# The last feature tile of an input projection moved behind the pair units, in two halves

### Which function is being tuned?

```python
for i in range(DEPTH):                      # 2
    a = rmsnorm(h, w['norm_mix'][i])
    zaq, zaf, zai, zag, zbqkv, zbg, zbb, zba, zc, zd = split_in(a @ w['w_in'][i])
    oA, sa = mixer_hgrn2(zaq, zaf, zai, zag, ...)
    oB, sb, bb = mixer_gdn(zbqkv, zbg, zbb, zba, ...)   # zbg gates the output of this mixer
    ...
    h = h + mix @ w['w_out'][i]
    h = h + peer(rmsnorm(h, w['norm_ffn'][i]), ...)
    ...

def mixer_gdn(zqkv, zg, zb, za, ...):
    qkv, new_buf = causal_dwconv(zqkv, buf, conv_w)
    q, k, v = split(silu(qkv))
    q = l2norm(q) * B_DK ** -0.5            # needs the sums of squares
    k = l2norm(k)
    loga = -exp(a_log) * softplus(za + dt_bias)
    o, S = gdn_chunked(q, k, v, sigmoid(zb), loga, S0)
    return rmsnorm(o, norm_w) * silu(zg), S, new_buf
```

### What does the change do?

The last feature tile no longer runs before units 12 and 13. Its first half runs behind unit 15, its second half behind the first state step, ahead of the sums of squares; ScalarE copies it out later to match. The squares `SQX` and the log-gate rows `LB` leave the buffer of the projection's input, which is still read, for places in the mixers' buffer, and the squares wait for the products of unit 15 instead of the end of the projection.

```diff
-    LB = region(2, 4, 128)
-    place["at"] = 2 * NB * 64
-    SQX = region(4, TOK)
...
     KDT = region(2, 256)
+    LB = region(2, 4, 128)
...
+    place["at"] = Wbase
+    SQX = region(4, TOK)
...
             for p in range(HUNITS // 2):
-                if FM_FIRST + 3 + p < NFM:
+                if FM_FIRST + 3 + p < NFM - 1:
                     feature_tile(L, FM_FIRST + 3 + p)
...
                 pair_scores(2 * p)
                 pair_scores(2 * p + 1)
+            feature_half(L, NFM - 1, "p")
+            state_step(0)
+            feature_half(L, NFM - 1, "s")
             counts.same(("w_in", L), ("fm", L, NFM - 1))
-            state_step(0)
             sums_of_squares()
             head_sums(SAMPLE)
...
             for p in range(HUNITS // 2):
-                if FM_FIRST + 3 + p < NFM:
+                if FM_FIRST + 3 + p < NFM - 1:
                     take(L, FM_FIRST + 3 + p)
...
             counts.same(("xc", L), ("xc", L, 5))
+            take(L, NFM - 1)
             act.wait_ge(pe_done, at("filled", "ss", L))
...
-            pool.wait_ge(pe_done, at("w_in", L))
+            pool.wait_ge(pe_done, at("filled", "hsc", L, HUNITS - 1, 0))
             for c in range(2):
                 pool.wait_ge(act_done, at("xc", L, c))
...
-            dve.wait_ge(pe_done, at("w_in", L))
+            dve.wait_ge(pe_done, at("filled", "hsc", L, HUNITS - 1, 0))
             for c in range(2, 4):
                 dve.wait_ge(act_done, at("xc", L, c))
...
             dve.wait_ge(dve_done, count("dve_done"))
+            dve.wait_ge(pe_done, at("w_in", L))
             for i in range(1, SAMPLE):
                 step_state(i)
```

More of the change, by code:

```diff
@@ L263, in trunk @@
     QKT = region(2, 4, 128)
-    LB = region(2, 4, 128)
-    place["at"] = 2 * NB * 64
-    SQX = region(4, TOK)
-    assert place["at"] <= KT * TOK - 2 * 4 * 128
     place["at"] = 0
@@ L309, in trunk @@
     KDT = region(2, 256)
+    LB = region(2, 4, 128)
+    assert place["at"] <= TMP + 7767
     place["at"] = TMP + 7767
```

### What does the profiler show before the change?

One profiled execution on the slowest core, in us unless ns is written; L12 is line 12 of the kernel. 1 busy time (PEld: TensorE's weight loads), 2 busy tenths in 40 slices (PEclk: granted clock), 3 DMA queues, 4 the chain that ended last, 5 costly groups with the idle time before them and its releaser, 6 DMA issues.

```text
span 3978.0 us, 59448 instructions
## 1 busy us (share of the span) xinstructions
PE 3850.3 (97%) x23204; PEld 3444.7 (87%) x23204; DVE 2868.6 (72%) x4845; ACT 1531.2 (38%) x2343; POOL 2293.0 (58%) x1456
## 2 busy tenths in 40 slices
PE   8999999999999999999899999999999999999997
PEld 6788699999989999999377886999998999999983
DVE  5765369946888779877557652799458887788874
ACT  1443255553333344333214432555433333444432
POOL 0132078886777567887301410888877774686752
PEclk9989999999999999999899899999999999999998
DMA  4201156666999999999322021566679999999973
GB/s 123 53 13 69 49 181 208 222 217 228 314 310 320 337 350 390 366 363 328 123 57 48 13 76 43 187 213 213 221 242 310 311 320 335 348 382 395 392 286 102
DMA packets 420055, 900.99 MB, mean 226 GB/s; under 512 B 94528, under 2 KB 242240, under 8 KB 418112
## 3 DMA queue, kind: packets, MB, share of 16 engines
q1 hardware_dynamic: 274368, 552.91, 40.7%
q0 software_dynamic: 90112, 268.76, 18.9%
q10 hardware_dynamic: 55296, 75.52, 5.2%
HBM read 773.87 MB, written 123.15 MB: 225 GB/s over the span
## 4 chain that ended last, share of the span: by engine, by line
PE 58%; POOL 14%; DVE 11%; DMA 9%; issue 5%; ACT 2%; another core or an unknown queue 0%; SPq 0%; DVEq 0%; ACTq 0%; POOLq 0%
PE banks L1411 12%; PE banks L1485 12%; PE banks L840 7%; PE banks L1423 7%; POOL peer_gates L2131 6%; POOL u_stage L2147 4%; DMA u_stage<-peer_ut 4%; DMA peer_gates<-peer_v,u_stage 3%; PE banks L1322 3%; PE banks L1340 3%; POOL u_stage L2139 3%; DVE normed L2799 2%; PE banks L1522 2%; DMA normed<-peer_ut 1%; PE banks L1158 1%
## 5 line engine op out<-in xcount | busy, mean ns | idle before, releaser
L2131 POOL DMA_INDIRECT peer_gates<-peer_v,u_stage x512 | 734.3, 1434 | 387.9 <-DVE normed L2799 153.6
L1485 PE MATMUL banks<-gated_parts,v_parts 128*128 128x320 f32 x6144 | 906.0, 310 | 12.3 <-DVE gated_parts L2846 8.7
L1485 PEld LDWEIGHTS banks<-gated_parts,v_parts 128*128 128x128 f32 x6144 | 902.7, 188 | 15.9 <-issue 15.8
L1411 PE MATMUL banks<-peer_x_parts,u_parts 128*128 128x448 f32 x3168 | 664.4, 367 | 0.8 <-DVE u_parts L2785 0.8
L1411 PEld LDWEIGHTS banks<-peer_x_parts,u_parts 128*128 128x128 f32 x3168 | 590.8, 188 | 47.1 <-DVE u_parts L2785 1.2
L2147 POOL DMA_INDIRECT u_stage<-dense_gelus,u_stage x256 | 395.1, 1543 | 106.3 <-issue 77.5
L2815 DVE SCALAR_TENSOR_TENSOR peer_gates<-peer_gates,u_stage 128x1024 f32<-128x1024 f32 x254 | 325.6, 1282 | 102.2 <-DMA peer_gates<-peer_v,u_stage 69.5
L1411 PE MATMUL banks<-peer_x_parts,low_s 128*128 128x448 f32 x1696 | 398.0, 367 | 0.7 <-issue 0.7
L2799 DVE SCALAR_TENSOR_TENSOR normed<-peer_gates,u_stage,normed 128x1024 f32<-128x1024 f32 x254 | 327.8, 1291 | 87.2 <-DMA peer_gates<-peer_v,u_stage 55.2
L2139 POOL DMA_INDIRECT u_stage<-gelus,u_stage x256 | 336.5, 1314 | 78.2 <-issue 78.1
L1918 ACT ACTIVATE u_stage<-banks 128x448 f32<-128x448 f32 x256 | 139.2, 544 | 617.8 <-PE banks L1411 469.7
(11 more groups left out here) (364 smaller groups left out, 6606.8 us busy)
## 6 DMA issues: line engine op xcount, KB each, us to landing
v_stage<-peer_v SPq DMA_DIRECT2D x256, 512.0 KB
u_stage<-peer_ut SPq DMA_DIRECT2D x244, 512.0 KB, 5.1
dense_gelus<-u_stage ACTq DMA_DIRECT2D x256, 224.0 KB
gates<-peer_gates SPq DMA_DIRECT2D x16, 2560.0 KB
u_stage<-gates SPq DMA_DIRECT2D x64, 640.0 KB
gated<-dense_gelus SPq DMA_DIRECT2D x256, 160.0 KB
x<-peer_ut SPq DMA_DIRECT2D x64, 512.0 KB, 4.7
u_raw<-peer_ut SPq DMA_DIRECT2D x64, 512.0 KB, 4.9
```

Source lines behind the costliest of these rows:

```text
L1411: ins = mm(PS[:, d % 2, 0:DW], u_part(n, a, k), XR[:, b, k, DENSE0:TOK], start=(k == 0 and m == 0), stop=(k == KT - 1 and m == 2))
L1485: ins = mm(vc[k][:, 0:PW3], VR[:, s, b, k * 128:(k + 1) * 128], HR[:, s, a, :], start=(j == 0 and m == 0), stop=(j == NKEYS - 1 and m == 2))
L2131: eng.indirect_dma_start(out=GU[:, t % 4, :], out_offset=None, in_=din["peer_v"].rearrange("l i j d -> (l i j) d"), in_offset=bass.Indirec ...
```

### How fast was the old version?

| | before |
|---|---|
| time, median of 3 (lowest to highest) | 3966.77 us (3959.92 to 3968.95) |
| profiled execution, its own time | 3979.84 us |
| its span | 3978.0 us |
| TensorE products, busy | 3850.3 us (97%) |
| VectorE / ScalarE / GpSimd, busy | 2868.6 (72%) / 1531.2 (38%) / 2293.0 us (58%) |
| mean granted TensorE clock | 0.980 of full speed |

### What did the forecast say?

TensorE and VectorE take turns, VectorE's order leaving a hole the tile fills; +5.7 us at one clock and -4 from the clock give about +2 a layer, +4 for both: 3971 us, range 3960 to 3983.

### What happened to the run time?

New time over old: 1.005, so close to no change.

| | before | after |
|---|---|---|
| median of 6 runs (lowest to highest) | 3963.35 us (3951.75 to 3980.18) | 3985.44 us (3967.61 to 3993.61) |
| ratio, 95% interval | | 1.005 (1.0026 to 1.0075) |
| profiled execution, its own time / span | 3979.84 / 3978.0 us | 3983.75 / 3981.9 us |
| mean granted TensorE clock | 0.980 | 0.976 |

The kernel became slower by about 20 us (the ratio; 22 by the medians). The page shows little of it: the busy times hardly move. The two profiled executions differ by only 3.9 us because that of before was long for its kernel: from the first layer's output projection to the tile ahead of the second layer's hole it took 1805.5 us, that of the changed kernel 1791.7, in a part that the change does not touch.

What follows compares the result with a forecast made beforehand.

Steps and rivals of the forecast that it cites:

- the hole: Ahead of unit 13: it can go only at 222.84, behind VectorE's last convolution and queries; nearly 7 us newly idle.
- the sum at one clock: Pair units through sums of squares: -0.6 units sooner, +7.9 tile behind them, -1.6 hidden waits, +5.7 us a layer.
- the clock's term: Sums of squares and following products: clock gives back 2.3 us and up to 3 more; estimated -4 us a layer.
- the way to a slower end: Nearly 7 us idle brings half speed forward onto half the tile: about 4 us a layer more, about 3980 us.

Runs made afterwards that it cites:

- the first filler: Changed kernel plus throwaway products in the idle hole, 8 ahead of unit 12 and 16 ahead of unit 13: 3978.72 us, ratio to before 1.004.

### Why was the prediction wrong?

The prediction was 3971 us, with a range from 3960 to 3983: about 2 us lost in each layer. The median measured was 3985.44 us.

**The main cause, outright.** The tile was moved from a stretch where VectorE sets the pace, and where 7.9 us of TensorE's work were free, to one where TensorE sets the pace itself. What it left is an idle hole of 6.7 us a layer (2.05 and 4.62), and in the hole TensorE's clock fell to half, some 13 us earlier than before, counted from the tile ahead of the hole. By the end of the sums of squares each layer was 6.6 and 6.8 us later; by the output projection 7.1 and 10.8 us, 17.9 of the 20 us lost. That the old place was free is shown by leaving the tile out: 16 us of products less, and the kernel still took 1.0006 (0.9989 to 1.0022) of the time before. That its place is the cause, and not the moved buffers, is shown by the new buffers with the tile in its old place: 0.9995 (0.9977 to 1.0013). And with only the second half moved, so that the first half filled the longer part of the hole, the ratio was 1.0009 (0.9994 to 1.0024), the sums ending within 0.3 us of before. That the half speed goes with the hole is shown by units 14 and 15, which come soon behind it: they took 3.4 to 3.6 us in all six layers traced with a hole left open (the changed kernel, the tile left out, the convolution moved), and 2.0 us in seven of the eight traced with the tile or throwaway products in it; in the eighth they took 3.5. With half the tile in the hole, which leaves 2.04 us of it, they ran at full speed in one layer and slower (3.2 us) in the other.

**Right: the hole.** The prediction read from the timeline that unit 13 can't start before VectorE has run its last convolution and the queries, at 222.84, and that nothing fills the time until then. It started at 224.02 in an execution that was 1.08 us later, so at 222.94. With the convolution moved behind the units, the wait ahead of unit 13 fell from 4.62 to 1.10 us.

**Right: the sum at one clock.** The prediction added -0.6 us (the units end sooner), +7.9 (the tile behind them) and -1.6 (waits for the squares that it hides): +5.7 us a layer. With throwaway products of the hole's own length in it, which kept the clock at 1.0 there in the first layer, the units of that layer ended 0.6 us sooner than before; the sums of squares, all at full speed, ended 2.4 us later, close to 5.7 less the 3.0 us that they gained (4.73 against 7.75 us).

**Wrong: the clock's term, -4 us a layer.** The prediction let the clock give back 2.3 us in the sums of squares and up to 3 in the products behind, and so came to +2 us a layer. The sums did give back 3.0. But that counted only what the clock would gain at the new place and not what it would lose at the old one. In the hole the granted clock fell to 0.55; the log sums and transposes between units 13 and 14 then took 4.7 instead of 2.9 us, units 14 and 15 3.6 instead of 2.0, and unit 13 about 1 us more: 4.4 us lost ahead of the tile. Behind the sums nothing came back: the half speed returned at 247, and the products from the sums up to the gated-delta stage took 11.9 us, as against 11.7 before (its first products, in the kernel before and in the changed one):

```profile
250.89 0.87 PE L1067 MATMUL banks<-kept,mixers 128*128 128x128 f32 x6
...
258.82 0.88 PE L1069 MATMUL banks<-kept,mixers 128*128 128x128 f32 x6
```

So the term was -4 and came out near +1: on the sum of 5.7 this gives the 6.6 measured. The throwaway products in the hole put the hole's half speed at 4.2 us: with them the sums ended 36.2 us after the tile ahead of the hole, without them 40.4 (first layer).

**Half right: the way to a slower end.** The prediction had named a half speed brought forward by the hole, with half of the tile running at it, and 3980 us. The half speed came forward, but it hit the log sums and the last units; the halves of the tile took 4.06 and 4.05 us in the first layer, as at a granted clock of 1.00 (4.04 and 4.05). It was treated as a risk where the rows already pointed to it: before, the clock fell with TensorE still issuing small products and no wait above 1.20 us, so there was reason to expect it no later with nearly 7 us of idle time in front of the same small products.

The Trainium skill, in "TensorE: Matmul & The Clock Gate", Part 1, has TensorE's clock at 1.2 GHz when idle and 2.4 GHz when busy. The trace agrees for the hole (no product from about 219.4 to 224.02, granted 0.55 then 0.50, where 1 is 2.4 GHz); the fall at 232 in the kernel before came behind waits of 1.20 us and less, without such an idle time.

**What stays open.** Between the sums and the output projection another 0.5 and 4.1 us were lost, where the half speed falls on other steps in each trace. It is not shown that the change causes this: with the tile left out, the trace has this point 5.7 and 6.7 us late, yet the times show no loss of that size (that execution took 9 us more than its kernel's median). Nor did filling the hole hold the clock in the second layer (0.73 and 0.70 in the log sums and the units, sums at 39.6), so the 4.2 us rest on one layer of one trace.

### What carries over to other kernels?

An engine that is 97% busy is not the bottleneck of every stretch: before moving its work, look at which engine's instruction ends last ahead of the next dependent step, and take the work as free where another engine sets the pace. The Trainium skill, in "Perfetto Trace Analysis", Optimization Strategy, says that kernels whose most-contended engine changes over time may gain from interleaving those regimes; the kernel before did so with the tile, the trace agrees, and undoing it cost 20 us. A gap of TensorE can cost twice, as idle time and as half speed behind it: 6.7 us of idle time brought 4.2 us of slower products here, and filler that computes nothing won them back in one layer; in the other it won 0.9 us at the same point.

### What did the runs show of the hardware that was not expected?

A product of full float32 with 288 columns took 0.49 us at full clock, and shows as two records in the trace (16 products, 32 records, 7.92 us); by the records 0.25 was taken for one, and the first filler was twice too long.

The same six steps of VectorE's convolution took 2.92 us alone and 7.94 us beside GpSimd's products, and its first two 1.83 instead of 0.62; moving work between engines' idle times is not free when the two run together. The Trainium skill, in "SBUF — State Buffer", Who interferes with whom, says that a VectorE instruction with two inputs in SBUF contends with a GpSimd instruction that reads SBUF, and that issue order decides which of the two blocks. The trace agrees for the six steps, which have two inputs: GpSimd's groups of 4.55 and 2.48 us, both reading SBUF, overlap the first 6.9 of the 7.94 us; GpSimd began 0.13 us ahead of VectorE, and the first step took 3.52 us instead of 0.75.
